# Two-layer transformer with eight experts: one loop over the experts on every engine, the next expert's rows gathered ahead of the last down block, the combination inside the next expert

### What does this kernel compute?

```python
def moe_swiglu(x, w_router, w_gate, w_up, w_down):      # x: 256 x 1024
    logits = x @ w_router                               # 8 experts
    top_logit, top_e = lax.top_k(logits, 2)
    top_w = softmax(top_logit)
    # for every expert e, for the tokens that chose it:
    y_e = (silu(x_e @ w_gate[e]) * (x_e @ w_up[e])) @ w_down[e]   # 1024 -> 3584 -> 1024
    # out[token] = sum over its two experts of top_w * y_e
```

### What does the change do?

The experts become one loop of eight turns on each engine, and blocks 1 to 6 of an expert an inner loop inside it; the code of each kind stands once. The flags are padded at both ends, so that a turn reads the kinds of the expert before, this one and the next. PE gathers the next expert's rows ahead of this expert's last two down units, and ACT and DVE split them there. The expert before is combined behind the first up and gate units, in plain fp32 (one matmul where there were two, no split of y), and the sums of down are opened by matmuls with zeros once its rows have been added. All semaphore targets of units, and the ring position, are computed from the two loop counters. The diff is cut to the parts above; the selection, the kinds, the sizes of units, the split and the products are as before.

```diff
+        def gather_at(c, w):
+
+            if w == P:
+                return 5 - c // 4, c % 4 * P
+            return (5, 7, 4, 6)[c // 2], c % 2 * w
...
+        def y_part(i, q):
+
+            return ge[:, q, 1, :] if i else gpost[:, 512 * q:512 * q + 512]
 
 
...
+            def load_unit(e, p, b, n, src):
+
+                landed = moe_landed(e, p, b) - 16
+                sp.compute_val(landed)
+                sp.wait_ge(lo_done, U_MOE + MOE_UNITS * e + (BLOCK_UNITS * b + p - 2 - RING2 + 1))
+                sp.wait_ge(raw_in[p], landed)
+                sp.nop(nofuse=True)
+                dst = moe_raw(e, p, b).rearrange("p (c n) -> p c n", c=n)
+                sp.dma_start(dst, src.rearrange("o p c n -> (o p) c n")).then_inc(raw_in[p], 16)
+
...
+            with sp.Fori(0, NE) as e:
+                load_gu(e, 2, 0, eu, 0)
+                load_gu(e, 4, 0, eg, 0)
+                with sp.Fori(1, MOE_BLOCKS) as b:
+                    load_gu(e, 0, b, eu, b)
+                    load_gu(e, 2, b, eg, b)
+                    load_dn(e, 4, b, b - 1)
...
+            def y_out(e, nt):
 
                 act.wait_ge(unit_used, U_MOE + MOE_UNITS * (e + 1))
                 for i in range(nt):
                     for q in range(2):
-                        ins = a.activation(y_part(0, i, q), ps[:, 2 * i + q, :], ACT.Copy)
-                        if i == nt - 1:
-                            ins.then_inc(yh_done[q], 1)
+                        ins = a.activation(y_part(i, q), ps[:, 2 * i + q, :], ACT.Copy)
+                ins.then_inc(y_sb, 1)
 
...
+            def first_block(e, tiles):
 
                 nt = len(tiles)
+                moe_hi(e, 5, 0)
+                if nt == 2:
+                    act.wait_ge(comb_ps[3], e)
+                if tiles[-1]:
+                    up_copy(e, 0, nt - 1, 1)
+                moe_hi(e, 0, 1)
+                moe_hi(e, 1, 1)
+                silu(e, 0, tiles, 3)
+                hT(e, 0, tiles)
                 act.wait_ge(pt_ps, e + 1)
-                a.activation(pt01[:, 0:nt, :], ps[:, 4, 0:nt * S].rearrange("p (i t) -> p i t", i=nt),
+                a.activation(pt01[:, 0:nt, :], ps[:, pt_bank(nt), 0:nt * S].rearrange("p (i t) -> p i t", i=nt),
...
+            def next_block(e, b, tiles):
+
+                moe_hi(e, 2, b)
+                moe_hi(e, 3, b)
+                if tiles[-1]:
+                    up_copy(e, b, len(tiles) - 1, BLOCK_UNITS * b - 1)
+                moe_hi(e, 4, b)
+                moe_hi(e, 5, b)
+                silu(e, b, tiles, BLOCK_UNITS * b + 1)
+                moe_hi(e, 0, b + 1)
+                moe_hi(e, 1, b + 1)
+                hT(e, b, tiles)
+
...
+            def enter(e, tiles):
+
+                moe_hi(e, 2, 0)
+                gather_hi(e, tiles)
+                moe_hi(e, 3, 0)
+                moe_hi(e, 4, 0)
+
+            act.wait_ge(routed, 1)
+            kind = act.value_load(flag[0:1, 1:2], min_val=0, max_val=NONE)
+            for n, tiles in enumerate(KINDS):
+                with act.If(kind == n):
+                    enter(0, tiles)
+            with act.Fori(0, NE) as e:
+                kind = act.value_load(flag[0:1, bass.ds(e + 1, 1)], min_val=0, max_val=NONE)
+                after = act.value_load(flag[0:1, bass.ds(e + 2, 1)], min_val=0, max_val=NONE)
+                for n, tiles in enumerate(KINDS):
+                    with act.If(kind == n):
+                        first_block(e, tiles)
+                        with act.Fori(1, MOE_BLOCKS) as b:
+                            next_block(e, b, tiles)
+                for n, tiles in enumerate(KINDS):
+                    with act.If(after == n):
+                        enter(e + 1, tiles)
+                with act.If(kind == 0):
+                    y_out(e, 1)
+                with act.If(kind >= 1):
+                    y_out(e, 2)
             act.dma_start(gfin, norm_ffn_post[1:2, :].partition_broadcast(P)).then_inc(post_in, 16)
-            last = act.value_load(flag[0:1, 2 * NE:2 * NE + 1], min_val=0, max_val=2)
...
+            def first_block(e, tiles):
+
+                moe_lo(e, 5, 0)
+                if tiles[-1]:
+                    up_add(e, 0, len(tiles) - 1)
+                moe_lo(e, 0, 1)
+                h(e, 0, tiles)
+                moe_lo(e, 1, 1)
+                hT(e, 0, tiles)
+
+            def next_block(e, b, tiles):
...
+            def enter(e, tiles):
+                moe_lo(e, 2, 0)
+                gather_lo(e, tiles)
+                moe_lo(e, 3, 0)
+                moe_lo(e, 4, 0)
+
+            kind = dve.value_load(flag[0:1, 1:2], min_val=0, max_val=NONE)
+            for n, tiles in enumerate(KINDS):
+                with dve.If(kind == n):
+                    select(0, tiles)
+                    enter(0, tiles)
+            with dve.Fori(0, NE) as e:
+                kind = dve.value_load(flag[0:1, bass.ds(e + 1, 1)], min_val=0, max_val=NONE)
+                after = dve.value_load(flag[0:1, bass.ds(e + 2, 1)], min_val=0, max_val=NONE)
+                for n, tiles in enumerate(KINDS):
+                    with dve.If(kind == n):
+                        first_block(e, tiles)
+                with dve.If(e > 0):
+                    add_out(e - 1)
+                for n, tiles in enumerate(KINDS):
+                    with dve.If(after == n):
+                        dve.wait_ge(pt_ps, e + 1)
+                        select(e + 1, tiles)
+                for n, tiles in enumerate(KINDS):
+                    with dve.If(kind == n):
+                        with dve.Fori(1, MOE_BLOCKS) as b:
+                            next_block(e, b, tiles)
+                for n, tiles in enumerate(KINDS):
+                    with dve.If(after == n):
+                        enter(e + 1, tiles)
             add_out(NE - 1)
-            dve.wait_ge(acc_done, 4 * NE)
...
             def combine(e, nt):
 
                 pe.wait_ge(pt_sb, e + 1)
-                pe.wait_ge(yl_done, 2 * e + 2)
+                pe.wait_ge(y_sb, e + 1)
                 for t in range(T):
                     for q in range(2):
                         for i in range(nt):
-                            for part in range(2):
-                                last = t_.matmul(ps[:, (2, 0)[t] + q, :], pt01[:, i, t * P:t * P + P],
-                                                 y_part(part, i, q), start=i + part == 0,
-                                                 stop=i == nt - 1 and part == 1)
+                            last = t_.matmul(ps[:, (2, 0)[t] + q, :], pt01[:, i, t * P:t * P + P],
+                                             y_part(i, q), start=i == 0, stop=i == nt - 1)
                         last.then_inc(comb_ps[2 * t + q], 1)
 
...
+            def into(u, e, p, b, tiles):
+                for a in range(2):
+                    if b is None:
+                        pe.wait_ge(xgl_done, 2 * e + a + 1)
+                    h, l = moe_unit(e, p + a, 0 if b is None else b, 4)
+                    for i, packed in enumerate(tiles):
+                        for cc in range(4):
+                            c = 4 * a + cc
+                            last = mm_tile(ps[:, 4 + 2 * i + u, :], lambda part: x_tile(part, i, c),
+                                           h[:, cc, :], l[:, cc, :], packed, c == 0, c == KC - 1)
+                    last.then_inc(unit_used, 1)
+
...
+            def open_sums(e, nt):
+
+                pe.wait_ge(acc_done, 4 * e + 4)
+                for i in range(nt):
+                    for q in range(2):
+                        t_.matmul(ps[:, 2 * i + q, :], zeros[:, :], ra[:, 0:512], start=True, stop=False)
+
+            def next_block(e, b, tiles):
+                nt = len(tiles)
+                if nt == 2:
+                    pe.wait_ge(pt_sb, e + 1)
+                into(1, e, 0, b, tiles)
+                if nt == 2:
+                    pe.wait_ge(mhl_done, MOE_BLOCKS * e + b)
+                into(0, e, 2, b, tiles)
+                pe.wait_ge(mhl_done, MOE_BLOCKS * e + b)
+                down(e, 4, b, tiles)
+                h_transpose(e, b, nt)
 
             pe.wait_ge(routed, 1)
-            with pe.Fori(0, NE // 2) as it:
-                for j in range(2):
-                    e = 2 * it + j
-                    kind = pe.value_load(flag[0:1, bass.ds(e, 1)], min_val=0, max_val=len(KINDS) - 1)
-                    last_e = pe.value_load(flag[0:1, bass.ds(e + NE, 1)], min_val=0, max_val=2)
-                    with pe.If(kind == 0):
-                        gather(e, 1)
-                    with pe.If(kind > 0):
-                        gather(e, 2)
-                    for nt in (1, 2):
-                        with pe.If(last_e == nt):
-                            combine(e - 1, nt)
-                    for n, tiles in enumerate(KINDS):
-                        with pe.If(kind == n):
-                            blocks(e, j, it, tiles)
```

(190 more changed lines are left out.)

282 lines of the change are left out of this document (82 added, 200 removed).

### Where does the old version spend its time?

One profiled execution on the slowest core, in us unless ns is written; L12 is line 12 of the kernel. 1 busy time (PEld: TensorE's weight loads), 2 busy tenths in 40 slices (PEclk: granted clock), 3 DMA queues, 4 the chain that ended last, 5 costly groups with the idle time before them and its releaser, 6 DMA issues.

```text
span 1752.8 us, 20853 instructions
## 1 busy us (share of the span) xinstructions
PE 1567.1 (89%) x7542; PEld 1300.7 (74%) x7543; DVE 1222.3 (70%) x1071; ACT 980.2 (56%) x896; POOL 79.6 (5%) x106
## 2 busy tenths in 40 slices
PE   6977999999979977999989969969978996997995
PEld 6966778878768855777778858857867875885884
DVE  4997545555558864566568858849876885885885
ACT  4335443345347754454457747747765765774774
POOL 0760000000000000000000000000000000000000
PEclk9987999999989988999999989989998998998998
DMA  9630255552459983566649959968986994995971
GB/s 324 201 97 24 93 189 189 190 191 97 155 185 340 363 304 97 194 221 233 217 169 369 369 183 364 375 242 286 379 321 220 367 375 171 359 373 205 364 284 39
DMA packets 200741, 425.82 MB, mean 243 GB/s; under 512 B 9886, under 2 KB 46962, under 8 KB 200562
## 3 DMA queue, kind: packets, MB, share of 16 engines
q1 hardware_dynamic: 195732, 419.57, 67.5%
q10 hardware_dynamic: 4830, 4.00, 0.7%
HBM read 422.49 MB, written 1.05 MB: 242 GB/s over the span
## 4 chain that ended last, share of the span: by engine, by line
PE 80%; DVE 8%; issue 7%; ACT 3%; DVEq 0%; DMA 0%; POOL 0%; SPq 0%; POOLq 0%; ACTq 0%
PE ps L1370 23%; PE ps L1372 22%; PE ps L1371 22%; PE ps L1773 3%; PE ps L1798 2%; DVE raw L932 2%; PE ps L1797 2%; PE ps L1839 1%; DVE w_lo L858 1%; DVE ra L1273 1%; ACT w_hi L513 1%; DVE w_lo L864 1%; PE ps L1785 1%; DVE ra L884 0%; DMA raw<-in_nsa_conv_w_in 0%
## 5 line engine op out<-in xcount | busy, mean ns | idle before, releaser
L864 DVE TENSOR_TENSOR w_lo<-raw,w_hi 128x2048 fp32r<-128x2048 f32 x336 | 763.8, 2291 | 152.5 <-ACT w_hi L513 151.6
L513 ACT ACTIVATE w_hi<-raw 128x2048 fp32r<-128x2048 f32 x336 | 642.8, 1917 | 156.4 <-PE ps L1372 102.3
L1370 PE MATMUL ps<-w_hi,ra 128*128 128x512 f32 (+2 forms) x1264 | 494.5, 391 | 4.2 <-DVE ra L975 2.1
L1372 PE MATMUL ps<-w_hi,ra 128*128 128x512 f32 (+2 forms) x1264 | 487.4, 386 | 0.0
L1371 PE MATMUL ps<-w_lo,ra 128*128 128x512 f32 (+2 forms) x1264 | 487.1, 385 | 0.0
L1370 PEld LDWEIGHTS ps<-w_hi,ra 128*128 128x128 f32 (+1 forms) x1264 | 236.6, 187 | 51.3 <-DVE ra L975 2.2
L1372 PEld LDWEIGHTS ps<-w_hi,ra 128*128 128x128 f32 (+1 forms) x1264 | 236.0, 187 | 49.0
L1371 PEld LDWEIGHTS ps<-w_lo,ra 128*128 128x128 f32 (+1 forms) x1264 | 236.6, 187 | 45.7
L1370 PE MATMUL ps<-w_hi,ht 128*128 128x512 f32 x536 | 213.0, 397 | 16.8 <-DVE ht L1312 15.3
L1372 PE MATMUL ps<-w_hi,ht 128*128 128x512 f32 x536 | 212.7, 397 | 0.0
L1371 PE MATMUL ps<-w_lo,ht 128*128 128x512 f32 x536 | 212.4, 396 | 0.0
(11 more groups left out here) (256 smaller groups left out, 1293.0 us busy)
## 6 DMA issues: line engine op xcount, KB each, us to landing
raw<-in_moe_w_up SPq DMA_DIRECT2D x112, 1024.0 KB, 7.2
raw<-in_moe_w_gate SPq DMA_DIRECT2D x112, 1024.0 KB, 7.1
raw<-in_moe_w_down SPq DMA_DIRECT2D x112, 1024.0 KB, 7.1
raw<-in_ffn_w_gate SPq DMA_DIRECT2D x22, 512.0 KB, 4.0
raw<-in_ffn_w_up SPq DMA_DIRECT2D x22, 512.0 KB, 4.9
raw<-in_ffn_w_down SPq DMA_DIRECT2D x11, 1024.0 KB, 4.9
raw<-in_nsa_conv_w_in SPq DMA_DIRECT2D x9, 1024.0 KB, 11.9
raw<-in_gmlp_w_in SPq DMA_DIRECT2D x8, 1024.0 KB, 5.0
```

Of the source, the lines that this page charges most:

```text
L513: a.activation(w_hi[:, (U_MOE + m) % PARTS, :], raw[:, moe_slot(m), :], ACT.Copy).then_inc(hi_done, 1)
L864: v.tensor_tensor(w_lo[:, s, :], raw[:, moe_slot(m), :], w_hi[:, s, :].bitcast(F32), ALU.subtract).then_inc(lo_done, 1)
L1370: t_.matmul(dst, lh, rh, start=start, stop=False)
L1372: return t_.matmul(dst, ll, rh, start=False, stop=stop)
```

### How fast was the old version?

| what | before |
|---|---|
| time, median of 3 runs | 1756.14 us (1756.09 to 1758.22) |
| profiled execution, its span | 1752.8 us |
| PE busy | 1567.1 us, 89% |
| DVE busy | 1222.3 us, 70% |
| ACT busy | 980.2 us, 56% |
| chain that ended last | PE 80%, DVE 8%, issue 7%, ACT 3% |
| moved by DMA | 425.82 MB, mean 243 GB/s |

### What did the forecast say?

PE was taken as the bound inside ordinary experts, leaving gains only at boundaries: 9 us from five ordinary ones, about 9 us entering the two-tile expert, about 2 us from last boundaries and start. That gave 1736 us, range 1698 to 1775.

### What happened to the run time?

New time over old: 1.0313, so slower.

| | before | after |
|---|---|---|
| time, median | 1756.12 us | 1812.48 us (1809.53 to 1813.93, 4 runs) |
| ratio | | 1.0313 (95% interval 1.0293 to 1.0333) |
| span of the profiled execution | 1752.8 us | 1807.3 us |
| pitch of one-tile experts | 142.8 us | 150.2 us |

The pitch is the time from the first transposes of the fourth expert's hidden values to those of the eighth, over four. It grew by 7.4 us.

A forecast was written before the change was run, and what follows sets the result against it.

The forecast's parts named there:

- one-tile experts gain only at the boundaries: Ordinary experts: PE 108.00 of 108.00 us busy inside, so gains only at boundaries, where 14.3 of 33.00 us are idle.
- gathering ahead: Boundary: gathering before the last down block fills about 3.4 us of waits for splits of hT and gathered rows.
- the 7.9 us: PE's issue ahead of the gather, 7.91 us; forecast to stay, given the branch chain, outer loop and three flags.
- the 2.95 us: Further PE issue idle behind the gather's first matmul, counted in the 14.3 us idle per ordinary boundary before the change.
- The opening matmuls: After the last combination: new wait for its sums, some 3 us; two opening matmuls add 0.5 us of work.
- The combination in plain fp32: Combination on PE: four matmuls of 512 columns take about 3.3 us instead of 2.09, scaled from the gather's 0.2 us.
- Entering the expert of two tiles: Boundary into the two-tile expert, with 10.26 us issue and 7.16 us wait before; forecast gain about 9 us.
- the 20: Total gain: five ordinary boundaries 9 us, entering two tiles about 9 us, last boundaries and start about 2 us.
- Inner loops: Inner loops over blocks: should cost little, since no back edge stands out in the dense FFN, where ScalarE loops too.
- The way named as the strongest to the other side: Two-counter waits and twice the branches could cost 1 us in each of 48 blocks, ending near 1785 us; slower 0.24.

### Why was the prediction wrong?

The forecast was 1736 us, 20 us faster; the change made the kernel 56 us slower (1812.5 us). Main cause: PE has to load its own program again at every boundary between experts. The change cuts an expert into pieces, each behind its own branch on the kind, with the code of the other kinds between the pieces. PE (TensorE) then stalls at four places per boundary, 12.4 us in all, while 16 KB packets of code arrive. With the same pieces put into one branch, and nothing else changed, the kernel took 1735.3 us, 77 us less, and from 1060 to 1720 us no such packet arrived instead of 39.

The kernel before shows the same signs, 10.9 us of issue at the boundary and six packets there (nine after), though no run took them away in it. So the loads explain why the time was not won, and are not by themselves the difference between the two kernels. That difference, 6.5 us at the boundary behind the third expert, is 1.5 us more issue, 0.5 us more wait, 1.9 us net from where the half clock falls, 1.6 us of combination and 1.0 us of opening matmuls. With the stalls gone the same boundary took 49.95 us, against 57.5 before and 64.0 in the changed kernel.

- That one-tile experts gain only at the boundaries, because PE is busy all the time inside them: right. The inner blocks went from 16.80 to 17.01 us, the boundaries carried the rest.
- That gathering ahead fills PE's waits for the splits of the hidden values and of the gathered rows: right as a mechanism between one-tile experts, as those two waits are gone. But it opened the way for stalls at the same place: 3.27 us ahead of the gather and 4.61 us inside it.
- "PE still leaves a chain of branches, so I keep the 7.9 us" (of issue time, ahead of the gather): this is the step that failed. The forecast took issue time for a fixed price of branches and flags, paid once per boundary, and dropped the 2.95 us that stood inside the gather. The runs show the loading of code in its place, paid where PE jumps to code that it no longer holds. It came to 12.4 us instead of 7.9. Two never-taken branches around two matmuls each changed the time by less than 1 us; the same two around larger bodies cost 133 us.
- The opening matmuls (with zeros, they start the sums of down): their wait, forecast at 3 us, was 3.95 us; the two themselves took 1.0 instead of 0.5 us, as they fell into the half clock. Removing wait and matmuls gave only 5 us in the kernel as changed: an expert's first part became 5.3 us shorter, and its boundary 4.0 us longer, because block 1, written out per kind, made the stalls 17.0 us where 12.4 stood.
- The combination in plain fp32, forecast at 3.3 us from the gather's matmuls, took 3.67 us. That it came near is luck: the 0.2 us of a gather's row was read at half clock (granted 0.51; at full clock, in the kernel with one branch, 32 such rows took 3.74 us, 0.12 us each), and four such matmuls were counted where the trace has eight rows, two for each fp32 matmul. The two errors nearly cancel.
- Entering the expert of two tiles, forecast as a gain of 9 us, nearly half of the 20: it lost 3.0 us (97.1 instead of 94.1 us from the last transposes ahead of it to its own second ones). The issue time went from 10.26 to 8.91 us, and the wait of 7.16 us for the split of the gathered rows gave way to one of 5.29 us for a unit of weights. The wait ahead of the first transposes grew from 4.46 to 7.66 us, and the opening's wait of 3.80 us came in.
- Missing from the sum: the half clock. Before, it fell in idle time and in the gather; after, 17 to 18 weight matmuls per boundary started 0.43 instead of 0.23 us apart, some 3.6 us, against 1.7 us that the gather gained.
- Inner loops: forecast as little, and little they cost, 0.21 us per block or 1.06 us per expert; written out, the blocks were back at 16.80 us. The way named as the strongest to the other side, waits computed from two loop counters at 1 us in each of 48 blocks, had the right direction, and five times the price that was measured. And writing the loops out made the kernel 14 us slower still, since more code had to be loaded at the boundaries.

That the kernel with one branch took nearly the forecast 1736 us does not bear the sum out: there the issue time between one-tile experts is gone, which the forecast had kept. That the two numbers meet is luck.

The Trainium skill, page "Runtime: NRT & Kernel Launch", section "Instruction fetch mechanics", says that an engine's program comes in 16 KiB blocks by DMA, ahead of need only in sequence, and that a taken branch to a block outside the window waits for a load. The packet size and the stalls at jumps agree (39 packets, 0.64 MB), and so do the loads in sequence: with the inner loops written out packets came during the blocks too, and these stayed at 16.80 us. The page also says that kernels prefer full unrolling where possible; here the kinds are known only at run time, and writing out the inner loops alone lost 14 us. It speaks of a window of two blocks, and also of 128 KiB for PE, which would be eight. The kernel with one branch jumps from the end of an expert over the code of two other kinds and back to the top of the loop without one load in the four boundaries from 1060 to 1720 us. An estimate: a turn runs some 200 matmuls and as many weight loads, over one and a half of the page's blocks of 256 instructions, and the end of the loop lies apart from them, so that more than two blocks in sequence were held. Where the page's two blocks say otherwise, the measurement decides.

What stays open: how much code PE keeps, and by what rule it gives it up. The runs bracket it only for this program. One-tile experts whose code lay in one piece ran without loads; with one more block written out per kind, or with two bodies to jump over, they did not. The total length of PE's program alone is not the rule, since the kernel with one branch is longer than the changed one and loads less. Length and place within a turn were not tried apart beyond that. Nor was the combination in plain fp32 tried by itself.

### What carries over to other kernels?

Idle time put down to "issue" on an engine with branches should be read beside the packets of its instruction queue before any order of work is changed: if 16 KB packets arrive in the same stretch, the stall belongs to the layout of the program. Give each case one branch that holds all its pieces (worth 77 us here), keep what a turn of the loop runs short and together, and check after every edit, also one that takes work away, that the packets did not come back. Ahead of that, gains of a few microseconds per turn can't be judged: here the same opening's removal was worth 5 us in one layout and cost 51 us in another.

### What did the runs show of the hardware?

- Code that never runs cost 133 us. Two never-taken branches per expert around large bodies lengthened the pitch from 137.4 (around small bodies) to 159.5 us.
- The number of branches did not show. Two more per expert, around two matmuls each that never run, left the time as it was (1734.7 and 1735.3 us). The Trainium skill, page "Advanced Engine Details and Errata", section "Control Flow Timing", gives a compare-and-branch about 108 ns; two per expert would be under 2 us by that, an estimate, which these runs can't resolve.
- Inner loops of one block on PE, ACT and DVE cost 0.21 us a turn, with no code packet on q8 while they ran.
- A stall of 4 us on PE can be followed by fp32r matmuls at half rate (0.43 us apart instead of 0.23, granted clock 0.50): ten behind the wait of 3.95 us, six behind the stall of 3.93 us, none behind a wait of 2.47 us in the kernel with one branch (granted 1.00). So the new wait of 3.95 us cost about 6 us, an estimate, with its opening left aside.
- A plain fp32 matmul stands as two rows in the trace. The combination's four took 3.67 us in eight rows at full clock, 0.46 us a row of 512 columns, where an fp32r matmul starts every 0.23 us.
